# Global attention: ordered query weights, four transfers of the maxima, and the eighth partial sum on TensorE

## The diff under test

The stationary queries of the maxima are 128 neighbouring queries instead of every fourth one. `neg_max` then holds 128 neighbouring queries in each of its four columns, and each column is laid into its stretch of the row by a transfer of its own, where one transfer moved four neighbouring elements per partition. GpSimd sums units 0 to 6 in six additions; for unit 7 TensorE multiplies `p_hi` by a constant tile with ones in columns 64 to 95, into the accumulation that holds the sums of `p_lo`.

```diff
-    ADDS = UNITS
+    BY_ADDS = UNITS - 1
+    ADDS = BY_ADDS
...
+        ones_low = sb("g_ones_low", [P, 2 * HD], F32R)
...
-                sp.dma_start(q_max[HD:HD + 1, n % QS].bitcast(F32).rearrange("o (p t) -> o p t", t=QT), neg_max[:, n % 2].bitcast(F32)).then_inc(max_placed[n % 2], 16)
+                for t in range(QT):
+                    row = q_max[HD:HD + 1, n % QS, t * P:(t + 1) * P].bitcast(F32)
+                    sp.dma_start(row.unsqueeze(2), neg_max[:, n % 2, t:t + 1].bitcast(F32)).then_inc(max_placed[n % 2], 16)
...
-                for u in range(1, UNITS):
+                for u in range(1, BY_ADDS):
...
-                if at >= SLOTS:
-                    before = at - SLOTS
+                before = at - SLOTS
+                if at >= SLOTS and before % UNITS < BY_ADDS:
                     act.wait_ge(added, ADDS * (before // UNITS) + max(before % UNITS, 1))
...
-                    last = nc.tensor.matmul(bank[:, e], q_all[:, n % QS, t::QT],
+                    last = nc.tensor.matmul(bank[:, e], q_all[:, n % QS, t * P:(t + 1) * P],
...
-                    pe.wait_ge(max_placed[n % 2], 16 * (n // 2 + 1))
+                    pe.wait_ge(max_placed[n % 2], 16 * QT * (n // 2 + 1))
...
+                for e in range(2 if u >= BY_ADDS else 0):
+                    last = nc.tensor.matmul(ob_ps[:], ones_low[:], p_hi[:, slot, e * QB:(e + 1) * QB], start=False, stop=False)
                 last.then_inc(high_used, 1)
```

More of the change, by code:

```diff
@@ L606, in _ @@
             pool.drain()
-            nc.gpsimd.memset(ones_high[:, ONE_HIGH:], 1.0).then_inc(filled, 1)
+            nc.gpsimd.memset(ones_high[:, ONE_HIGH:], 1.0)
+            nc.gpsimd.memset(ones_low[:].bitcast(F32), 0.0)
+            pool.drain()
+            nc.gpsimd.memset(ones_low[:, ONE_LOW:ONE_HIGH].bitcast(F32), 1.0).then_inc(filled, 1)
             def combine(n):
@@ L684, in reduce @@
                     nc.vector.drain()
-                    at_least(dve, max_placed[n % 2], 16 * (n // 2))
+                    at_least(dve, max_placed[n % 2], 16 * QT * (n // 2))
                     nc.vector.tensor_scalar(neg_max[:, n % 2], row_max[:], -1.0, None, ALU.mult).then_inc(max_ready, 1)
```

## What the kernel has to compute

```python
def one_block(qblk):
    s = jnp.einsum('bkgqd,bksd->bkgqs', qblk, k).astype(jnp.float32) * scale
    p = jax.nn.softmax(s, axis=-1).astype(v.dtype)
    return jnp.einsum('bkgqs,bksd->bkgqd', p, v)
```

## Baseline

| | |
|---|---|
| profiled execution | 3032.3 us, span 3030.7 us |
| busy over the span | PE 93%, PEld 76%, DVE 55%, ACT 44%, POOL 30% |
| 600 to 800 us: busy | PE 186.57, PEld 145.37, DVE 175.38, ACT 149.63, POOL 186.52 us |
| granted clock there | 1.00 |
| weight load, maxima (L724) / scores (L741) | 309 ns / 189 ns |
| `row_max` (128x8 to 128x4) / `neg_max` (128x4), DVE | 161 ns / 486 ns |

### Its profile

How to read it: one execution, slowest core, us unless ns; L and a number is a source line. 1 busy time by engine, 2 the same in 40 slices (tenths; PEclk the granted TensorE clock), 3 DMA queues, 4 the chain that set the end, 5 groups by cost and what they waited for, 6 DMA issues and landing times. The chain is left out here.

```text
span 3030.7 us, 38875 instructions
## 1 busy us (share of the span) xinstructions
PE 2827.5 (93%) x12978; PEld 2318.1 (76%) x12978; DVE 1659.6 (55%) x2193; ACT 1329.4 (44%) x1882; POOL 910.1 (30%) x683
## 2 busy tenths in 40 slices
PE   7999499999999969979969999999999999999998
PEld 5888377777777738958858888888888888888887
DVE  5666388888888838855534432354224542254322
ACT  3222177777777738953323322244223432233221
POOL 1221189999999945532200000000001000010000
PEclk9999699999999979989979999999999999999999
DMA  5333611111111022348873343343434343343432
GB/s 174 107 107 98 159 25 32 30 29 34 27 34 29 18 78 79 83 139 206 235 215 98 97 147 90 110 134 97 151 90 134 109 125 118 93 151 97 122 94 83
DMA packets 473643, 308.96 MB, mean 102 GB/s; under 512 B 62451, under 2 KB 440579, under 8 KB 473148
## 3 DMA queue, kind: packets, MB, share of 16 engines
q1 hardware_dynamic: 443484, 274.46, 32.2%
q0 software_dynamic: 6496, 19.42, 2.0%
q10 hardware_dynamic: 23552, 13.64, 1.5%
HBM read 236.79 MB, written 66.40 MB: 100 GB/s over the span
## 5 line engine op out<-in xcount | busy, mean ns | idle before, releaser
L1686 DVE TENSOR_TENSOR f_w_lo<-f_w_raw,f_w_hi 128x1024 fp32r<-128x1024 f32 x256 | 313.8, 1226 | 864.3 <-ACT f_w_hi L1638 864.1
L1638 ACT ACTIVATE f_w_hi<-f_w_raw 128x1024 fp32r<-128x1024 f32 x256 | 271.4, 1060 | 980.4 <-PE f_down L122 553.1
L626 POOL TENSOR_TENSOR p_sum<-p_sum,p_hi 128x1024 f32<-128x1024 f32 x192 | 458.9, 2390 | 33.1 <-issue 25.1
L120 PE MATMUL f_up<-f_h,f_w_hi 128*128 128x512 f32 x1024 | 400.9, 391 | 19.7 <-DMA f_h<-h_split 19.7
L120 PE MATMUL f_down<-f_act_hi,f_w_hi 128*128 128x512 f32 x1024 | 401.2, 392 | 0.0
L122 PE MATMUL f_up<-f_h,f_w_lo 128*128 128x512 f32 x1024 | 399.8, 390 | 0.0
L121 PE MATMUL f_up<-f_h,f_w_hi 128*128 128x512 f32 x1024 | 399.8, 390 | 0.0
L122 PE MATMUL f_down<-f_act_hi,f_w_lo 128*128 128x512 f32 x1024 | 398.8, 389 | 0.0
L121 PE MATMUL f_down<-f_act_lo,f_w_hi 128*128 128x512 f32 x1024 | 398.3, 389 | 0.0
L679 DVE TENSOR_REDUCE part_max<-m_ps 128x1 f32<-128x1024 f32 x251 | 306.8, 1222 | 116.9 <-PE m_ps L724 116.9
L1614 POOL TENSOR_TENSOR f_rstd<-f_var,f_half 128x4 f32<-128x4 f32 x4 | 5.1, 1285 | 1186.3 <-DVE f_var L1706 1186.3
(11 more groups left out here) (202 smaller groups left out, 4841.3 us busy)
## 6 DMA issues: line engine op xcount, KB each, us to landing
f_w_raw<-in_w_ffn_up SPq DMA_DIRECT2D x128, 512.0 KB, 4.1
f_w_raw<-in_w_ffn_down SPq DMA_DIRECT2D x128, 512.0 KB, 3.8
f_h<-h_split SPq DMA_DIRECT2D x32, 512.0 KB, 5.7
x_in<-in_x SPq DMA_DIRECT2D x16, 512.0 KB, 4.2
q_split<-q_out ACTq DMA_DIRECT2D x16, 512.0 KB, 3.3
q_turned<-w_raw SPq DMA_DIRECT2D x16, 512.0 KB, 3.4
q_all<-q_turned SPq DMA_DIRECT2D x32, 256.0 KB, 3.3
wq_in<-q_split SPq DMA_DIRECT2D x32, 256.0 KB, 2.8
```

The costliest lines, as they stand in the source:

```text
L120: nc.tensor.matmul(out, stat_hi, mov_hi, start=first, stop=False)
L626: nc.gpsimd.tensor_tensor(p_sum[:, s], first, p_hi[:, (UNITS * n + u) % SLOTS].bitcast(F32), ALU.add).then_inc(added, 1)
L1638: nc.scalar.activation(w_hi[:, s], w_raw[:, s], ACT.Copy).then_inc(w_hi_made, 1)
L1686: nc.vector.tensor_tensor(w_lo[:, s], w_raw[:, s], w_hi[:, s].bitcast(F32), ALU.subtract).then_inc(w_lo_made, 1)
```

## On the chip

About level: a run takes 0.26% more time than it did.

The kernel takes 3037.51 us after the change (median of 15 runs) where it took 3029.71 us before (15 runs beside them): the ratio is 1.0026, with a 95% interval from 1.0019 to 1.0033, so 5.8 to 10.0 us slower. The prediction was 3040 us, slower than before.

A forecast was written before the change was run, and what follows sets the result against it. The prediction took the four transfers, holding the next group's scores, to bound the global attention stage: about 22.3 us a group instead of 22.02, with GpSimd's relief included. Over 32 groups that gave +9 us: 3040 us, range 3014 to 3072.

The forecast's parts named there:

- the late landing: Four transfers of the maxima, global attention stage: last lands 2.0 to 2.7 us after issue, next scores 0.3 to 1.2 us late.
- the path over `p_lo`: Global attention loop TensorE to ScalarE to VectorE and back, closed without GpSimd: 21.7 us a group once GpSimd is relieved.
- GpSimd's hold: GpSimd's o_sum seemed to hold VectorE's negation of the maxima (0.49 us); relieving GpSimd gives back about 0.3 us a group.
- TensorE's added products: Two products in the unit where TensorE afterwards waits for o_a: about 0.47 us, nearly all absorbed.
- The ordered weight loads: TensorE's weight loads of the maxima get shorter, but load under running products: nothing gained.
- 0.3 us of slack: Slack in the unit following the late scores, taken to absorb 0.3 us of their 0.3 to 1.2 us delay.
- The ends of the stage: Ends of the global attention stage, outside its repeating groups: about nothing.
- the +9 us: Global attention stage: 32 groups at about 22.3 us instead of 22.02 us give +9 us.
- The way to the other side: Four transfers 0.45 us apart, landing in 2.0 us, stay hidden: 21.7 us a group, 3020 us; faster had chance 0.30.

## Review

### Why the prediction was right

**The main cause.** The maxima of a group are laid into a row by transfers on the SP queue, and the scores of the next group need them. One transfer was replaced by four. Each issue holds the queue for 0.60 us, and each transfer lands 2.0 us after its issue, so the scores are released 3.97 us behind the first issue. Before, they began 3.07 us behind it and the transfer had long landed. TensorE now stands idle there in every group, 0.75 us on average. Part of that is made up by shorter waits elsewhere (on `p_lo` 9.1 us instead of 12.0 in 300 us, on `o_a` none instead of 4.2), and a group takes 22.34 us instead of 22.04, on average over the stage. With the transfers and the ordered weights alone the kernel took 3035.80 us against 3029.35 before; with the whole change, but the four transfers moved ahead of a store on the queue, about 0.5 us sooner, it took 3018.57 instead of 3037.51 us. No other change stood between those last two: the late landing is the loss.

**GpSimd was full, and its relief is worth something, but not its own length.** The prediction held that GpSimd is busy but for the 0.16 us between its instructions, and that it reaches the others only through VectorE's negation of the maxima, which seemed held until GpSimd's `o_sum` ended. So taking 2.55 us of work off GpSimd was to give some 0.3 us a group, down to 21.7 us, where the path from TensorE over ScalarE and VectorE closes without GpSimd. With the eighth sum moved to TensorE, and the strided weights and the one transfer kept, a group took 21.82 us on average, 0.22 us less than before, and the kernel 3018.67 us, 10.7 us less than before. Of these, 6.7 us are the 30 distances between groups; another 3.3 us lie at the end, where from the last transfer of the maxima to the end of the last `o_sum` 29.7 us pass instead of 33.0.

The negation fell from a median of 484 to 182 ns in that run. In the kernel before it ended 0.02 us behind `o_sum` (701.64 against 701.62), and in the kernel after, where `o_sum` ends at 706.10, at 706.13. With the transfers and the ordered weights alone, where GpSimd kept all its additions, the negation began only 0.06 us ahead of the end of `o_sum` (701.27 against 701.33), and it took 0.17 us. So its length goes with how long `o_sum` still has to run. That one engine holds the other is inferred from these ends; no run changed the negation alone. The Trainium skill, page "SBUF — State Buffer", section "Who interferes with whom", says that VectorE's `tensor_scalar` can enter a mode that takes the pair of ports it shares with GpSimd, and that the later of the two then blocks until the other's instruction ends. The ends above agree with the blocking; no trace here shows the mode.

That the path over `p_lo` is what bounds the 21.8 us is read from the waits: with the sum alone moved, TensorE's scores waited for `p_lo` in all 14 groups, 9.6 us. It is not shown by a run of its own, and the negation still ended 0.02 to 0.06 us behind `o_sum` there, so a small rest of GpSimd's hold may be left.

**The gain and the loss don't add.** The sum on TensorE alone takes 10.7 us off, the transfers and ordered weights alone add 6.5 us; together they add 7.8 us. A group lasts as long as its slowest closed path: 21.8 us when GpSimd is relieved and the one transfer stays, but 22.2 to 22.3 us over the four transfers, whether GpSimd is relieved (22.31) or not (22.21). So the relief disappears behind the wait.

**TensorE's added products cost little.** They were expected to take 0.47 us in a unit after which TensorE waited for `o_a` anyway, and to be nearly all absorbed. With the sum alone moved, that wait, 4.2 us in 14 groups before, is gone, and the kernel is faster. With the four transfers in both kernels, a group takes 22.21 us without the products and 22.31 us with them, so at most 0.1 us a group is theirs.

**The ordered weight loads give next to nothing, as predicted.** They fall from 309 to 188 ns, but they run under products. The step from a pair of maxima products to the score products behind it is 0.47 us with strided loads and 0.46 us with ordered ones (medians where nothing is waited for). No run took the order of the weights by itself. The Trainium skill, page "SBUF — State Buffer", section "Door 1: The DMA port swizzle (why `[64,N]` ≈ `[32,N]`)", describes lines of 16 bytes and a price for each step to a new line. A step of four float32 values is 16 bytes, and the longer load here, 309 against 188 ns, agrees.

**The sizes.** The prediction took 0.55 to 0.6 us per issue and 2.0 to 2.7 us for the landing, because the row it read mixed two kinds of transfer into `q_max`; measured are 0.60 and 2.0 us, so the lower end of the landing and the upper end of the issues were right. From the first issue to the release it had 3.65 to 4.5 us, and 3.97 came. It had the first issue 0.3 us sooner; it came 0.83 us behind the end of `row_max` instead of 1.10, so 0.27 us sooner. The scores are then 3.97 - 3.07 - 0.27 = 0.63 us late, and with the 0.3 us of slack that the prediction assumed, 0.33 us a group is left; 0.30 came. The slack itself was not measured.

**Where luck helped.** The 22.3 us a group were picked from a range of 22.0 to 22.95 us. The ends of the stage were taken for nothing: in the profiled executions the end, from the last transfer of the maxima to the end of the last `o_sum`, fell from 33.0 to 30.3 us, while the 30 distances added 8.9 us. So the +9 us that was forecast came out near the +7.8 us measured although it left out the 2.7 us. When the stage begins can't be told from these traces: GpSimd's first addition lies between 378.2 and 380.7 us in the six of them.

**The way to the other side.** Transfers quick enough to stay hidden, at 3020 us, needed issues 0.45 us apart, and they are 0.60. Started half a microsecond sooner, the same transfers are nearly hidden, at 3018.57 us.

### What to carry to other kernels

Cutting a small transfer into four to please another engine costs three issues, 1.9 us of its queue here, however few bytes each moves; look up what slack the consumer had (1.0 us here) before doing it. Look then at what stands ahead of it on the queue: the store ahead of the maxima could wait, and swapping the two was worth 18.9 us. Relieving an engine that is full by the trace is worth only the distance to the next-longest path, not the work taken off it: here 0.22 us a group for 2.55 us of work.

### What had not been expected of the hardware

The landing of a tiny transfer went with the partitions that it reads, which here is also the number of its pieces: 2.0 us for 128 partitions with one element or with four, 1.8 us (1.7 to 2.0) for 32 partitions with four. The issue was about 0.6 us in all three (596, 601 and 592 ns).
